# Order of work in an encoder layer on eight cores: the key chain and gates beside the last key products, z and queries inside the recurrence, roots apart from their sums, the second gate in its own tile

## The chip, the cores and the metric

The kernel runs on all 8 cores of one Trainium2 chip. The cores do not exchange anything: each computes 64 of the 512 positions of the output, and repeats what it needs of the others. The metric is the device time of the slowest core, in microseconds; a smaller number is better.

## The reference, cut to what matters

```python
h = rmsnorm(x, norm_mix_g)                       # x (1, 512, 1024)
aq, ak, av, dq, dk, dv, dz, db, da, mq, gates = split(h @ w_in)
y_attn = windowed_gqa(rmsnorm(aq), rmsnorm(ak), av, sink, rel_bias_table)
# gated DeltaNet, both directions, 8 heads of 64, chunks of 64 positions
q, k, v = split(silu(conv5([dq, dk, dv])));  q = l2norm(q) * 64 ** -0.5;  k = l2norm(k)
beta, g = sigmoid(db), -exp(a_log) * softplus(da + dt_bias)
o = gated_delta_rule(q, k, v, g, beta, forward) + gated_delta_rule(..., backward)
y_dn = rmsnorm(o, out_g) * silu(dz)
y_mem = cross_attention(rmsnorm(mq), mem_n @ w_kv)   # 256 memory rows, 4 heads of 128
g_attn, g_dn, g_mem = split(sigmoid(gates))
x = x + (g_attn * (y_attn @ w_a) + g_dn * (y_dn @ w_d) + g_mem * (y_mem @ w_m)) @ w_out
u = conv3(rmsnorm(x) @ w_up) + b
x = x + (silu(u_gate) * u_val) @ w_down              # 2816 wide
```

## The kernel before

Everything is float32. Each engine (PE, ACT, DVE, POOL, and SP for the transfers) walks the same list of steps, `ORDER`, made by `walk_order` (L293 on), and does its own share of each step in that order. So an engine that waits in one step holds up its share of every later step. The steps:

- `x`, `xn`, `mx`, `mxn`: the norm of x and of the memory rows, and their transposes. PE's part of `("mx", m)` waits for `m_scaled`, which DVE's L1827 gives at the end of `("mxn", m)`.
- Products with weights are cut into `piece` steps. A unit of weights is 512 KB, and SP loads units in the order of their use (`load_unit`, L766) into a ring of `RAW_N` = 5 places, to which further areas are added as they fall free (`RAW_MORE`). `dn` (c = 0 to 3 keys, 4 to 7 values), `akv` and `mkv` units are split into a high and a low part first (ACT L1402, DVE L1700). `zq`, `am`, `gate`, `by`, `up` are wide products of eight or four units, two halves each (PE L881, L885); `bap` are the gate columns (L914), `akv` the attention keys and values (L957).
- Product results lie in 4 PSUM banks, `g_bank`, dealt out in order. A product claims all of its banks before its first matmul (`g_claim`): it waits until what lay there four fills earlier has been read. `dn` has 2 fills, `bap` 2, `akv` 4, wide ones 2. Four other banks, `d_bank`, serve transposes and the recurrence.
- A `dn` result is read by ACT (first tap, L1458) and then by DVE (eight more operations, L1773), which frees the banks; then ACT forms `silu_of(c)`.
- The key chain: `nat` (transposes of the keys, evacuated by ACT L1565, squared by POOL L2165), then in `("dnnorm", 0)` the sums (DVE L1863, L1754), the root (ACT L1425), the inverse (L1739) and the scaling of the keys (POOL L2170, DVE L1871); `kT` transposes the keys. The gates: `baT`, `gates_s` (softplus and sigmoid, ACT L1553 to L1558), `gates_a` (DVE L1845 to L1855), after which POOL can start `decs`.
- The query chain: `dqT` transposes q of `zq` (once ACT has read all of `zq`, L1465 to L1468), ACT and DVE form the taps (L1571, L1879), `qsilu`, `qss`, `qn` the norm.
- The recurrence, the "lane": for five slots of two chunks each, `decs`, `dec`, then six levels of an inverse by halves (`levw`, PE L1034, copied by ACT L1642; `levy`, PE L1048 and L1052, read by DVE L2019), `uw`, `mn`, a chain over the seven other places, and the scan. Each `levw` needs a masked copy `nm` from POOL (L2220). The list `fill` (products, attention, memory attention, norms) is dealt out between the lane's steps in proportion to hand-written weights; the last 18 entries are kept for the scan.
- A root: DVE gives a sum (`mean` adds one to `var_made`), ACT's `root` waits for it and takes the square root in place (`sqrt_made`), DVE's `by_root` waits for that. Both shares lie in one step (`anorm`, `mqnorm`, `("mknorm", 1)`); ACT's share is the wait and the root.
- The gates of the three branches are tanh values in the tile `tg` (branches 0 and 1, one after the other) and `tgd` (branch 2). `by` multiplies a branch's product with its gate (DVE L1782). `g_full` counts filled banks in the order of `G_FIRST`, the order in which the products begin.

In the order before, `bap`, all of `zq`, the key chain and the gates come after the last `dn`, then `akv`, `kT`, `dqT` and the lane. Half of the second gate's units come before `("by", 0)` and half behind it.

Of the kernel before, what the change touches and what calls it, by code (L numbers as in the profile page):

```python
# [17 lines left out]
D, SEQ, P = 1024, 512, 128  # L18
# [5 lines left out]
AH, AKV, AD = 8, 2, 64  # L24
# [29 lines left out]
RES_W = 384  # L54
TILES = 5
# [11 lines left out]
RAW_N, HI_N = 5, 3  # L67
# [225 lines left out]
def walk_order():  # L293

    order = [("xn", 0), ("xn", 1), ("x", 0), ("xn", 2), ("x", 1), ("xn", 3), ("x", 2), ("xn", 4), ("x", 3), ("x", 4), ("hown",), ("hkey",)]
    for c in range(8):
        order += pieces("dn", c)
        order += {0: [("bias_a",)], 2: [("mxn", 0)], 3: [("mxn", 1)], 4: [("mx", 0)], 5: [("mx", 1)]}.get(c, [])
    natural = [("nat", 0, t) for t in range(TILES)]
    dq = pieces("zq")  # L300
    order += pieces("bap") + dq[0:2] + [("baT",)] + dq[2:4] + natural[:2] + dq[4:6] + natural[2:4] + dq[6:8] + natural[4:] + dq[8:]
    order += [("gates_s",), ("dnnorm", 0), ("edge_a",)] + pieces("akv") + [("edge_k",), ("gates_a",), ("kT",), ("edge_n",), ("dqT",)]
# [6 lines left out]
    fill += first[0:2] + [("anorm2",)] + first[2:4] + [("mqnorm",)] + first[4:6] + [("mqnorm2",)] + first[6:]  # L309
    fill += others[0:1] + [("mknorm", 0)] + others[1:2] + [("mknorm", 1)] + others[2:4] + [("mknorm", 2)] + others[4:5] + [("qss",)] + others[5:7] + [("qn",)] + others[7:]  # L310

    others = halves("gate", 0) + halves("gate", 1)[:8]
# [5 lines left out]
    fill += by[:4] + [("edge_q",)] + by[4:] + [("edge_m",)] + halves("gate", 1)[8:] + halves("by", 1) + halves("gate", 2)  # L318
# [121 lines left out]
def encoder_layer(nc, W, out, stop=None):  # L440
# [7 lines left out]
    with ctx:  # L448
# [124 lines left out]
        tg = after("tg", [P, 2, RES_W])  # L573
# [91 lines left out]
        ROOTS = {st: i for i, st in enumerate(st for st in ORDER if st[0] in ("xn", "mxn", "dnnorm", "anorm", "mqnorm") or st == ("mknorm", 1))}  # L665
# [720 lines left out]
        def _(act):  # L1386
# [35 lines left out]
            def root(v):  # L1422
# [21 lines left out]
            def product_out(key):  # L1444
# [43 lines left out]
                elif kind == "gate":  # L1488
# [6 lines left out]
                    if b == 1:  # L1495

                        act.wait_ge(*g_freed(G_FIRST[("by", 0)]))
# [820 lines left out]
```

## Time and profile before

| | us |
|---|---|
| median of 3 runs | 477.45 (475.74 to 479.57) |
| the profiled execution, its own time | 478.04 |
| its span, slowest core (core 4) | 476.2 |
| the other cores' spans | 464.8 to 473.1 |
| PE busy / idle in the span | 415.3 / 60.9 |
| DVE, ACT, POOL busy | 211.2, 157.0, 105.6 |
| transfers | 85.07 MB, 54% of the span on the 16 DMA engines |

The span is from the first to the last instruction. PE is the matmul engine, PEld its weight loads, DVE is VectorE, ACT ScalarE, POOL GpSimd. Matmuls are pipelined and their ends are modelled, so a busy PE need not be at its peak. The granted clock is the share of TensorE's full clock that was let through.

### The profile page before, as it was taken

The page shows a single profiled execution, that of the slowest core. Times are in us where ns is not written, and L with a number is a line of the kernel's source. Part 1 is how long each engine was busy: PE and PEld are TensorE (multiplying, and loading weights), DVE is VectorE, ACT ScalarE, POOL GpSimd, SP SyncE. Part 2 cuts the span into 40 slices and gives each one's busy share as a digit, 9 for nine tenths or more (in the row PEclk, how much of TensorE's full clock was granted, in tenths as well). Part 3 has the DMA queues.
Part 4 walks back from the last instruction along what each step waited for, and adds up shares of the span by engine and source line. Part 5 has one row for each costly group of instructions (what it writes and reads, how often), then busy time and mean ns, then how long its engine had stood idle before and what let it go on. Part 6 is the DMA issues. An engine that isn't in the chain of part 4 may idle for free.

```text
span 476.2 us, 14772 instructions; the slowest of 8 cores (464.8 to 476.2 us)
## 1 busy us (share of the span) xinstructions
PE 415.3 (87%) x6582; PEld 269.6 (57%) x6582; DVE 211.2 (44%) x466; ACT 157.0 (33%) x338; POOL 105.6 (22%) x101
## 2 busy tenths in 40 slices
PE   1589999968897879998898997969688889999996
PEld 1489998438454557775556664537444644444531
DVE  1857896136416674741593542145412210333530
ACT  3734872346454333232232131110003121433420
POOL 0250000213522290275554255120000000000000
PEclk9999999998899898999998999989899989999999
DMA  7972222482154122258141129564599989999941
GB/s 218 345 237 90 90 89 68 119 256 90 45 175 138 45 92 63 73 159 255 47 136 45 47 92 295 195 218 140 183 312 332 340 285 329 315 337 341 325 160 23
DMA packets 23705, 85.07 MB, mean 179 GB/s; under 512 B 2627, under 2 KB 3419, under 8 KB 23515
## 3 DMA queue, kind: packets, MB, share of 16 engines
q1 hardware_dynamic: 23643, 84.14, 54.2%
q8 instruction: 52, 0.85, 0.8%
q14 instruction: 10, 0.08, 0.1%
HBM read 83.85 MB, written 0.27 MB: 177 GB/s over the span
## 4 chain that ended last, share of the span: by engine, by line
PE 76%; DVE 10%; issue 6%; ACT 4%; DMA 3%; SPq 0%; DVEq 0%; ACTq 0%
PE g_bank L881 17%; PE g_bank L951 11%; PE g_bank L885 9%; PE d_bank L1034 5%; PE g_bank L961 5%; PE d_bank L1048 4%; PE g_bank L864 4%; PE g_bank L871 3%; PE d_bank L841 2%; DMA xt<-in_xs 2%; PE g_bank L873 2%; PE d_bank L849 1%; DMA raw<-in_stream 1%; DVE sc L1951 1%; PE d_bank L1111 1%
## 5 line engine op out<-in xcount | busy, mean ns | idle before, releaser
L2220 POOL TENSOR_TENSOR nm<-nn,cst 128x512 f32<-128x512 f32 x30 | 41.4, 1380 | 45.3 <-PE d_bank L1034 27.5
L1034 PE MATMUL d_bank<-yx,nm 64*64 64x64 f32 x800 | 30.4, 228 | 11.2 <-issue 6.0
L1034 PEld LDWEIGHTS d_bank<-yx,nm 64*64 64x64 f32 x800 | 27.1, 141 | 22.2 <-issue 19.3
L881 PE MATMUL g_bank<-raw,ho 128*32 128x512 f32 x248 | 35.7, 609 | 1.5 <-DVE dnc L1773 1.1
L2019 DVE TENSOR_TENSOR yx<-yx,d_bank 128x512 f32<-128x512 f32 x24 | 16.4, 685 | 46.0 <-PE d_bank L1052 24.2
L1048 PEld LDWEIGHTS d_bank<-wx,yx 64*64 64x64 f32 x768 | 25.3, 138 | 18.6 <-issue 17.1
L1773 DVE SCALAR_TENSOR_TENSOR dnc<-g_bank,par,dnc 128x270 f32<-128x270 f32 x64 | 28.9, 494 | 14.8 <-ACT dnc L1458 13.9
L1700 DVE TENSOR_TENSOR w_lo<-raw,w_hi 128x1024 fp32r<-128x1024 f32 x18 | 23.1, 1290 | 25.4 <-ACT w_hi L1402 25.4
L1048 PE MATMUL d_bank<-wx,yx 64*64 64x64 f32 x768 | 28.6, 225 | 5.3 <-ACT wx L1642 4.6
L1642 ACT COPY wx<-d_bank 128x512 f32<-128x512 f32 x24 | 14.0, 585 | 53.3 <-PE d_bank L1034 53.3
L951 PE MATMUL g_bank<-hT_hi,w_hi 128*128 128x274 f32 x128 | 27.9, 300 | 1.3 <-DVE hT_lo L1761 1.3
L951 PE MATMUL g_bank<-hT_lo,w_hi 128*128 128x274 f32 x128 | 27.5, 297 | 0.0
L951 PE MATMUL g_bank<-hT_hi,w_lo 128*128 128x274 f32 x128 | 27.4, 296 | 0.0
L2094 DVE SCALAR_TENSOR_TENSOR u_c<-d_bank,par,u_c 128x64 f32<-128x64 f32 x44 | 9.5, 277 | 39.9 <-ACT u_c L1674 39.8
L1052 PE MATMUL d_bank<-yx,wx 64*64 64x64 f32 x640 | 23.7, 223 | 2.0 <-issue 2.0
L1402 ACT CAST w_hi<-raw 128x1024 fp32r<-128x1024 f32 x18 | 18.7, 1047 | 15.5 <-DMA raw<-in_stream 8.1
L841 PE MATMUL d_bank<-cst,xt 128*128 128x128 f32 x40 | 9.8, 428 | 15.9 <-DMA cst<-in_consts 9.7
L951 PEld LDWEIGHTS g_bank<-hT_hi,w_hi 128*128 128x128 f32 x128 | 21.0, 197 | 2.3 <-DVE hT_lo L1761 1.7
L1052 PEld LDWEIGHTS d_bank<-yx,wx 64*64 64x64 f32 x640 | 20.7, 135 | 2.2 <-issue 2.2
L951 PEld LDWEIGHTS g_bank<-hT_lo,w_hi 128*128 128x128 f32 x128 | 21.1, 197 | 0.0
L951 PEld LDWEIGHTS g_bank<-hT_hi,w_lo 128*128 128x128 f32 x128 | 21.1, 196 | 0.0
L885 PE MATMUL g_bank<-raw,he 128*32 128x256 f32 x248 | 20.6, 397 | 0.0
(432 smaller groups left out, 845.8 us busy)
## 6 DMA issues: line engine op xcount, KB each, us to landing
raw<-in_stream SPq DMA_DIRECT2D x67, 512.0 KB, 4.7
raw_more<-in_stream SPq DMA_DIRECT2D x29, 512.0 KB, 8.6
raw_late<-in_stream SPq DMA_DIRECT2D x21, 512.0 KB, 9.4
raw_hi<-in_stream SPq DMA_DIRECT2D x18, 512.0 KB, 8.1
raw_chain<-in_stream SPq DMA_DIRECT2D x9, 512.0 KB, 7.9
xt<-in_xs SPq DMA_DIRECT2D x5, 512.0 KB, 10.1
cst<-in_consts SPq DMA_DIRECT2D x1, 1519.5 KB, 18.5
mx<-in_mem SPq DMA_DIRECT2D x1, 1024.0 KB, 6.8
```

Source lines behind the costliest of these rows:

```text
L841: last = nc.tensor.transpose(bank[:, i * rows:(i + 1) * rows], src, perm)
L864: last = mm(bank[OWN * h + q:OWN * h + q + 32, :], act_[:, kt, q:q + 32], w[:, 512 * h:512 * h + 512], start=first, stop=final)
L881: last = mm(bank[OWN * h + q:OWN * h + q + 32, :], own[:, q:q + 32], w[:, 512 * h:512 * h + 512], start=first, stop=final)
L885: last = mm(beside[32 * j:32 * j + 32, 0:256].rearrange("p (g c) -> p g c", g=2), borders, columns[:, j // 2, j % 2], start=first, stop=final)
L951: last = mm(banks[b][:, 0:BANK_W], w[:, k, :], x_[:, kt, b * BANK_W:(b + 1) * BANK_W], start=start, stop=stop)
L961: last = mm(banks[b][:, :], x_[:, kt, b * P:(b + 1) * P], w[:, k, :], start=start, stop=stop)
L1034: last = mm(bank[half_rows[1 - g], h * CHUNK:(h + 1) * CHUNK], nm[half_rows[g], b, l % 2, h, :], yx[half_rows[g], b, 1, h, :], start=True, ...
L1048: last = mm(banks[0][half_rows[1 - g], cols], yx[r, b, 0, h, :], wx[r, b, h, :], start=True, stop=True)
L1052: last = mm(banks[1][r, cols], wx[r, b, h, :], yx[r, b, 0, h, :], start=True, stop=True)
L1700: v.tensor_tensor(lo_of(u), raw_of(u), hi_of(u).bitcast(F), ALU.subtract).then_inc(lo_made, 1)
L1773: ins = v.scalar_tensor_tensor(y, g_filled(fg + b)[:, j:j + n], param("conv", j * 12 + (c + 4) % 12), y, ALU.mult, ALU.add)
L2220: say(g_.tensor_tensor(nm[:, b, l % 2], nn[:, b], eight(pair_mask(l)), ALU.mult), nm_made)
```

## The change

1. `RAW_N` is 6 instead of 5.
2. In the stage of `dn`, `("mx", 0)` comes behind `dn` 3 and `("mx", 1)` and `bap` behind `dn` 4; `baT` and the first two `nat` behind `dn` 5; the other three `nat`, `gates_s`, a new step `dnsq` (the sums of `dnnorm`) and `gates_a` behind `dn` 6. Behind `dn` 7 come `dnnorm` (root, inverse and scaling), `edge_a`, `akv`, `edge_k`, the first unit of `zq`, `kT`, and the lane.
3. The other seven units of `zq` and `dqT` are at the head of `fill`; `qsilu`, `qss` and `qn` follow within the first three units of `am`.
4. The squares of the attention keys are three steps `akvsq` inside `am`. ACT's roots of `anorm`, `mqnorm` and `mknorm` are steps of their own, `root`, some pieces behind their sums.
5. `tg` has a part for each of the first two gates; all of gate 1 comes before `("by", 0)`, and ACT's wait for `by` 0 at gate 1 is gone.

```diff
-RAW_N, HI_N = 5, 3
+RAW_N, HI_N = 6, 3
...
     natural = [("nat", 0, t) for t in range(TILES)]
+    behind = {0: [("bias_a",)], 2: [("mxn", 0)], 3: [("mxn", 1), ("mx", 0)], 4: [("mx", 1)] + pieces("bap"), 5: [("baT",)] + natural[:2],
+              6: natural[2:] + [("gates_s",), ("dnsq",), ("gates_a",)]}
     for c in range(8):
-        order += pieces("dn", c)
-        order += {0: [("bias_a",)], 2: [("mxn", 0)], 3: [("mxn", 1)], 4: [("mx", 0)], 5: [("mx", 1)]}.get(c, [])
...
+        order += pieces("dn", c) + behind.get(c, [])
+    order += [("dnnorm", 0), ("edge_a",)] + pieces("akv") + [("edge_k",)]
+    wide = halves("zq")
+    order += flat(wide[:2]) + [("kT",), ("edge_n",)]
...
-    small = [("gates_b",)] + [("nat", 1, t) for t in range(TILES)] + [("qsilu",)]
+    small = [("gates_b",)] + [("nat", 1, t) for t in range(TILES)]
+    fill = sum(([a, b] for a, b in zip(wide[2:], small)), []) + wide[2 + len(small):] + [("dqT",)]
     big = halves("am")
-    fill = sum(([a, b] for a, b in zip(big, small)), []) + big[len(small):] + [("anorm",)]
+    squares_a = [("akvsq", kg) for kg in range(3)]
+    fill += big[0:2] + [("qsilu",)] + big[2:4] + [("qss",)] + big[4:6] + [("qn",)] + sum(([a, b] for a, b in zip(big[6:], squares_a)), []) + big[9:] + [("anorm",)]
     first = halves("mkv", 0)
...
+    fill += first[0:2] + [("root", "a")] + first[2:3] + [("anorm2",)] + first[3:4] + [("mqnorm",)] + first[4:6] + [("root", "mq")] + first[6:7] + [("mqnorm2",)] + first[7:]
...
-    others = halves("gate", 0) + halves("gate", 1)[:8]
+    others = halves("gate", 0) + halves("gate", 1)
...
-    fill += by[:4] + [("edge_q",)] + by[4:] + [("edge_m",)] + halves("gate", 1)[8:] + halves("by", 1) + halves("gate", 2)
+    fill += by[:4] + [("edge_q",)] + by[4:] + [("edge_m",)] + halves("by", 1) + halves("gate", 2)
...
-                    if b == 1:
-
-                        act.wait_ge(*g_freed(G_FIRST[("by", 0)]))
-                    for src, dst in zip(wide_filled(fg), parts_of((tgd if b == 2 else tg)[:])):
+                    for src, dst in zip(wide_filled(fg), parts_of(tgd[:] if b == 2 else tg[:, b])):
...
-                elif kind == "anorm":
-                    root(st_a[:, 0:14])
-                elif st == ("mknorm", 1):
-                    root(st_m[:, 0:8])
-                elif kind == "mqnorm":
-                    root(st_m[:, 8:11])
+                elif kind == "root":
+                    root(*{"a": (st_a[:, 0:14], ("anorm",)), "mk": (st_m[:, 0:8], ("mknorm", 1)), "mq": (st_m[:, 8:11], ("mqnorm",))}[a[0]])
...
-                    inverse_root(st_d[:, 0:TILES, :], 1, None, dn_inverse)
+                    mean(st_d[:, 0:TILES, :], 1)
+                elif kind == "dnnorm":
+                    by_root(st_d[:, 0:TILES, :], ("dnsq",), None, dn_inverse)
```

## Rows read from the trace of the kernel before

**Rows 1.** The page's chain that ended last: shares of the span by engine.

```profile
PE 76%; DVE 10%; issue 6%; ACT 4%; DMA 3%; SPq 0%; DVEq 0%; ACTq 0%
```

**Rows 2.** Stages of core 4: busy us of each engine, granted clock, DMA share, GB/s.

```profile
60.00:72.00 12.00, 12.00 (x98) 12.00 (x98) 11.38 (x22) 8.54 (x18) 0.00 (x0) 1.00 0.28 89
...
156.00:168.00 12.00, 11.12 (x212) 8.30 (x213) 6.81 (x12) 5.29 (x8) 3.40 (x3) 0.86 0.16 56
312.00:324.00 12.00, 8.82 (x182) 5.32 (x184) 6.32 (x17) 1.46 (x3) 3.33 (x3) 0.86 0.79 267
432.00:444.00 12.00, 12.00 (x144) 5.03 (x140) 4.36 (x20) 4.15 (x12) 0.00 (x0) 1.00 1.01 333
```

**Rows 3.** The chain in order of time, `dn` stage: start us, us, what.

```profile
36.05 24.71 PE g_bank L951 x192
60.77 0.87 PE d_bank L841 x8
```

**Rows 4.** PE's timeline from `bap` to the lane: start, us, instructions [idle before <-releaser].

```profile
80.83 0.67 PE L914 MATMUL g_bank<-hT_hi,w_ba 128*32 128x274 f32 x8
...
85.88 1.06 PE L881 MATMUL g_bank<-raw,ho 128*32 128x512 f32 x8 [1.15 <-DVE dnc L1773]
...
105.30 0.36 PE L957 MATMUL g_bank<-w_hi,hkey_hi 128*128 128x256 f32 x1 [3.83 <-DVE w_lo L1700]
...
117.07 0.28 PE L1336 MATMUL d_bank<-edge,cst 64*64 64x8 f32 x4 [1.58 <-DVE edge L1973]
...
121.00 1.10 PE L992 MATMUL d_bank<-dec,cst 128*128 128x512 f32 x2 [0.86 <-POOL dec L2201]
...
124.90 0.66 PE L1208 MATMUL d_bank<-g_slot,cst 64*64 64x20 f32 x8 [1.19 <-DVE dqs L1879]
```

**Rows 5.** DVE's timeline, 54 to 125 us.

```profile
54.84 1.28 DVE L1827 SCALAR_TENSOR_TENSOR mx<-mx,st_x,g_mem 128x1024 f32<-128x1024 f32 x1
...
81.90 3.73 DVE L1773 SCALAR_TENSOR_TENSOR dnc<-g_bank,par,dnc 128x270 f32<-128x270 f32 x8 [2.39 <-ACT dnc L1458]
...
105.35 2.46 DVE L1863 TENSOR_REDUCE st_d<-key_squares 128x8 f32<-128x512 f32 x4
...
109.16 0.18 DVE L1734 TENSOR_SCALAR st_d<-st_d 128x40 f32<-128x40 f32 x1
...
121.28 3.57 DVE L1879 SCALAR_TENSOR_TENSOR dqs<-d_bank,par,dqs 128x66 f32<-128x66 f32 x16 [1.83 <-ACT dqs L1571]
```

**Rows 6.** ACT's timeline, 103 to 122 us: `zq`'s evacuation, the gates, the query taps.

```profile
103.93 0.38 ACT L1465 ACTIVATE zs<-g_bank 128x256 f32<-128x256 f32 x1
...
104.62 0.29 ACT L1468 COPY q_n<-g_bank 128x128 f32<-128x128 f32 x1
105.47 0.27 ACT L1554 ACTIVATE sp<-sp 128x80 f32<-128x80 f32 x1 [0.56 <-DVE sp L1842]
105.76 1.28 ACT L1555 ACT_TABLE_LOAD   x1
...
110.45 0.27 ACT L1558 ACTIVATE ba<-ba 128x80 f32<-128x80 f32 x1
```

**Rows 7.** ACT's timeline at the first root in the lane.

```profile
155.94 0.22 ACT L1425 ACTIVATE st_a<-st_a 128x14 f32<-128x14 f32 x1 [3.34 <-DVE st_a L1734]
```

**Rows 8.** PE's timeline at the first two roots in the lane.

```profile
156.88 0.27 PE L1048 MATMUL d_bank<-wx,yx 64*64 64x64 f32 x2 [4.26 <-ACT wx L1642]
...
172.70 1.15 PE L1034 MATMUL d_bank<-yx,nm 64*64 64x64 f32 x32 [0.62 <-DVE yx L2019]
...
176.72 1.15 PE L1034 MATMUL d_bank<-yx,nm 64*64 64x64 f32 x32 [2.20 <-issue]
```

**Rows 9.** POOL's timeline there, the masked copies for `levw`.

```profile
174.30 5.44 POOL L2220 TENSOR_TENSOR nm<-nn,cst 128x512 f32<-128x512 f32 x3
```

**Rows 10.** DVE's timeline at the branch product of the first gate.

```profile
311.61 1.02 DVE L1782 SCALAR_TENSOR_TENSOR merged<-tg,g_bank 128x512 f32<-128x512 f32 x2 [11.59 <-PE g_bank L885]
```

**Rows 11.** PE's timeline just behind that.

```profile
315.18 1.98 PE L1034 MATMUL d_bank<-yx,nm 64*64 64x64 f32 x32 [3.71 <-DVE yx L2019]
```

More of the change, by code:

```diff
@@ L299, in walk_order @@
[L299 to L302, printed above, removed]
+        order += pieces("dn", c) + behind.get(c, [])
+    order += [("dnnorm", 0), ("edge_a",)] + pieces("akv") + [("edge_k",)]
+    wide = halves("zq")
+    order += flat(wide[:2]) + [("kT",), ("edge_n",)]
@@ L572, in encoder_layer @@
         osq = after("osq", [P, 4, T])
-        tg = after("tg", [P, 2, RES_W])
+        tg = after("tg", [P, 2, 2, RES_W])
         here = at_end[0]
@@ L663, in encoder_layer @@
         SIG = {"g_full": g_full, "unit_used": unit_used}
-        ROOTS = {st: i for i, st in enumerate(st for st in ORDER if st[0] in ("xn", "mxn", "dnnorm", "anorm", "mqnorm") or st == ("mknorm", 1))}
+        ROOTS = {st: i for i, st in enumerate(st for st in ORDER if st[0] in ("xn", "mxn", "dnsq", "anorm", "mqnorm") or st == ("mknorm", 1))}
         ROOT_SS = {st: i for i, st in enumerate(st for st in ORDER if st[0] in ("xn", "mxn"))}
@@ L1420, in own_filled, with root @@
                 return own_of(f, cols)
-            def root(v):
+            def root(v, st):
                 act.wait_ge(var_made, ROOTS[st] + 1)
@@ L1532, in _ @@
                     activation(scr[:], xt[:, t, :], ACT.Square, accum_out=st_x[:, t:t + 1]).then_inc(ss_made, 1)
-                    root(st_x[:, t:t + 1])
+                    root(st_x[:, t:t + 1], st)
                 elif kind == "mxn":
@@ L1566, in _ @@
                 elif kind == "dnnorm":
-                    root(st_d[:, 0:TILES, :])
+                    root(st_d[:, 0:TILES, :], ("dnsq",))
                 elif kind == "dqT":
@@ L1856, in _ @@
                     ins.then_inc(slots_made, 1)
-                elif kind == "dnnorm":
+                elif kind == "dnsq":
                     for t in range(TILES):
@@ L1900, in _ @@
                     ins.then_inc(mk_scaled, 1)
+                elif kind == "akvsq":
+                    kg = a[0]
+                    if kg == 0:
+                        link(v.memset(st_a[:], 1.0))
+                    g_evacuated(G_FIRST[("akv",)] + kg)
+                    squares(st_a[:, AH + 2 * kg:AH + 2 * kg + 2], akv_n[:, kg, 0:ATTN_KV], AD, room)
                 elif kind == "anorm":
-                    link(v.memset(st_a[:], 1.0))
                     g_evacuated(G_FIRST[("am",)])
-                    for b in range(3):
-                        g_evacuated(G_FIRST[("akv",)] + b)
                     squares(st_a[:, 0:6], aq_n[:], AD, room)
-                    for kg in range(3):
-                        squares(st_a[:, AH + 2 * kg:AH + 2 * kg + 2], akv_n[:, kg, 0:ATTN_KV], AD, room)
                     mean(st_a[:, 0:14], AD)
```

10 lines of the change are left out of this document (5 added, 5 removed).

## The prediction, made before the change was run

> **What bounds the kernel now.** I read the page first: the chain that ended last lies 76% on PE, 10% on DVE and only 3% on a transfer [rows 1]. So the kernel is bound by PE's own list of instructions, and what can be won is time in which PE stands still, or runs at the lower of its two clocks. Then the stages [rows 2]. In the `dn` stage PE is busy for all 12.00 us of 12, and DVE for 11.38: whatever is put there meets a DVE that is nearly full. In the last third PE is again busy for 12.00 us of 12 while the transfers are at 1.01, and no row of PE's waits there names a transfer, so that part moves as a block with whatever comes ahead of it: an earlier end of the recurrence frees its areas earlier and shifts it unchanged. The stages 156 to 168 and 312 to 324 show a granted clock of 0.86: part of each ran at 1.2 instead of 2.4 GHz, and (1 - 0.86) x 12 = 1.7 us of full clock went missing in each. Both stand right behind a PE gap of about 4 us [rows 8, 11]. So I count 1.7 us with such a gap where the stage shows it.
>
> Then the gaps themselves, in PE's timeline. Between the last `dn` and the lane there are five: 1.15, 3.83, 1.58, 0.86 and 1.19 us, 8.6 us in all [rows 4]. In the lane the ones that this change can reach are 4.26, 0.62, 2.20 [rows 8] and 3.71 us [rows 11].
>
> **The first part: the front, up to the lane.** I follow the clock of the old trace with the new order. One `dn` takes 24.71 / 4 = 6.18 us of PE, one `mx` 0.87 [rows 3].
>
> `mx` 0 behind `dn` 3: PE is there at 36.05 + 3 x 6.18 = 54.6, but DVE ends the scaling that PE waits for at 54.84 + 1.28 = 56.1 [rows 3, 5]. A new gap of **+1.5**.
>
> `bap` and `mx` 1 behind `dn` 4: `dn` 5 claims the banks of `dn` 4. DVE frees the banks of a `dn` 85.88 - 80.83 = 5.05 us after PE is through with it [rows 4]: ACT's taps, then 3.73 us of DVE [rows 5]. Cover is `mx` 0.87 and `bap` 5.05 - 1.15 = 3.90, together 4.77, so 0.3 us of wait takes the place of 1.15: **-0.85**.
>
> The banks of `akv`: this is the largest cost. `akv` has four fills and claims all four banks, which now hold `dn` 6 and `dn` 7 (in the old order: `bap` and `zq`). Nothing of PE's lies between `dn` 7 and `akv`, so at least the 5.05 us of a freeing are bare. And DVE and ACT are late. Count from the end of `dn` 6 on PE, as 0. PE: three `nat`, twelve transposes, by the eight of `mx` in 0.87 us and with their signals some 1.6 [rows 3], then `dn` 7, end at 7.8. DVE: ACT's taps and eight operations to 4.7, a split of `akv`'s weights 1.2 (as many columns as the scaling at 54.84 [rows 5]), the sum of `gates_s` 0.2, so 6.1. `dnsq` takes from 105.35 to 109.34 in the old trace, 4.0 us [rows 5]: 10.1. ACT's share of `gates_s` starts when DVE's sum is there and takes 105.47 to 110.72 = 5.25 us, three table loads included [rows 6]: 11.4. Only then can ACT do the first tap of `dn` 7, and `gates_a` on DVE waits for the same sigmoid and needs an estimated 1.1 us more for its small operations: 12.5. The eight operations of `dn` 7 follow, 3.73, and `akv` starts at 16.4. PE stands 16.4 - 7.8 = 8.6 us. Behind the waiting DVE and ACT everything else of the key chain is queued too, but `akv` itself, 105.30 to 117.07 - 1.58, 10 us [rows 4], covers the root, the inverse and the scaling. Below, the cost is 5.05 (if DVE and ACT were in time), above some 10 (a slower clock or slower POOL squares). I take 8.6, because each term is a row. The old gap of 3.83 ahead of `akv` goes, as its units are loaded and split during `dn`: 8.6 - 3.83 = **+4.8**.
>
> Small ones: `zq` now claims banks of `akv`, which ACT has to read first, +0.5. `edge_k` finds its squares made: -1.58. `decs` waits for POOL behind `kT` with no `dqT` for cover: 1.4 for 0.86, +0.5. The wait of the gate sums for the query taps goes: -1.19. Together **-1.8**. The front comes to +1.5 - 0.85 + 4.8 - 1.8 = **+3.6 us**. The sixth place in the ring costs nothing: one more 512 KB load ahead of constants that PE needs only after `dn` 0, and a transfer share of 0.28 in that stage [rows 2].
>
> At this place a rule of the Trainium skill can be laid beside a row. The row shows an ACT table load of 1.28 us and the next activation right behind it, so that the three switches of the gates fit into 5.25 us [rows 6]. The Trainium skill, "ScalarE: Activation LUTs", section "What ACT_TABLE_LOAD costs", states 1.283 us for the load and 1.38 us of drain with it, 2.66 us for each switch; by that rule the gates would take 4.1 us longer than the row, and the gap ahead of `akv` would be an estimated 12.7 us. The trace agrees on the load and not on the drain, so the sum goes by the row.
>
> **The second part: the lane.** The seven units of `zq` (9 us of PE) are moved, not added, and cost or bring nothing by themselves. The lane's own waits matter.
>
> The query chain is now tight. `dqT` stands right behind the last half of `zq`, and ACT has to read `zq` first: 103.93 to 104.91, 1.0 us, and some 0.4 us of signals and half a piece [rows 6]: +1.4 (2.7 if a table load of 1.28 falls into it). Between `dqT` and `qss` the planner puts two halves of `am`, `levw`, `levy` and two more, about 4.8 us of PE. The chain needs DVE's taps, 3.57 [rows 5], and on ACT taps, silu and square, by the 0.27 to 0.38 of its small operations [rows 6] some 1.9 for the larger ones, and signals: 5.9. So +1.1 (0 to 2.4). Together **+2.5 us**.
>
> The root of `anorm`: ACT waited 3.34 us in it for DVE's sums [rows 7], with the copy `wx` queued behind, and PE stood 4.26 us for that copy [rows 8]. With the root some pieces behind the sum, the sum is there: **-4.26**, and **-1.7** for the clock of 156 to 168 [rows 2]. The table load that the root needs stays, in ACT's idle time. The root of `mqnorm` in the same way: **-0.62** [rows 8]. The 2.20 us right behind it I do not count: PE waited there until POOL's second long copy was done [rows 9], and POOL's work stays; nothing excludes a gain of 2.20 and 1.7 of clock, if POOL was late only because ACT was.
>
> The second gate: the product `by` 0 stands ahead of the second half of gate 1 in PE's list, but DVE waited until 311.61, 11.59 us, for a piece of PE's [rows 10]. The reason is in the code, which makes it the last piece of gate 1: `g_full` counts banks in the order of their first piece, and gate 1 had begun before `by` 0 and ended behind it. Everything of the lane on DVE was queued behind that wait, and PE stood 3.71 us [rows 11]. With gate 1 whole ahead of `by` 0 this goes: **-3.71**, and **-1.7** of clock at 312 to 324 [rows 2]. The lane comes to 2.5 - 4.26 - 1.7 - 0.62 - 3.71 - 1.7 = **-9.5 us**. `mknorm`'s root and the DVE squares in three parts had cover of products before and have it after: 0.
>
> **Sum.** +3.6 - 9.5 = -5.9 us. The profiled execution took 478.04 us with a span of 476.2; it would take 472.1. The median of the runs is 0.6 lower, 477.45, so the forecast is **471.6 us**, 1.2% less.
>
> **The rivals.** (A) My sum, roughly 469 to 474 us: chance 0.45; two thirds of it below the bound of 472.7.
>
> (B) The lane gives more. POOL was late only because ACT was, so 2.2 + 1.7 us go too, and DVE meets `dn` 7 in time (5.05 for 8.6): 471.6 - 3.9 - 3.5 = 464.2. For it speaks that the recurrence has more products between its steps than before; against it that every row of the gates' chain is a wait on something measured. Chance 0.23.
>
> (C) Half of the lane's 12.0 us comes back as waits on POOL's copies, as one such wait of 2.20 stood right behind the removed one [rows 8, 9]: 471.6 + 6.0 = 477.6. Chance 0.18.
>
> (D) The gates' chain on ACT is longer than its row, as table switches fall between other functions: three more loads of 1.28 [rows 6] are +3.8, 475.4. The rule on the drain above would do this, with 4.1 for 3.8. Chance 0.04, as the trace bears it out so little.
>
> (E) Slower than before: the recurrence's own latency is the bound in the lane, not the order of ACT's queue. Then all of 4.26 + 0.62 + 3.71 and the 3.4 of clock return at the next step, and the costs remain: 477.45 + 3.6 + 2.5 = 483.6. It decides from the point where 10.7 of the 12.0 us return. Against it: the two waits of 3.34 and 11.59 us are of ACT and DVE on things that the lane doesn't need. Chance 0.10.
>
> **How the numbers follow.** About 1% is what a measurement of this kernel can tell from no change, 4.8 us. Faster by over 1%: 0.30 of A, all of B, a share of what is unnamed, 0.57. Within 1%: 0.15 of A, C, D, the rest to 0.32. Slower: E and 0.01, 0.11. The range that should hold 8 in 10 leaves out the outer part of B and E and the end of C: 465 to 478.
>
> **What would show the steps right or wrong.** In the new profile: a PE gap of about 8.6 us ahead of the first L957, released by DVE's L1773, with ACT busy on the gates' loads until just before; small gaps at `dqT` and `qss`; no wait of ACT at L1425 for a DVE sum in the lane; no DVE wait near 11 us at L1782; `decs` some 6 us earlier than 121.0. I am wrong if the gap ahead of `akv` is over 12 us, if new waits on L2220 appear where the removed ones were, or if the end of the lane doesn't move.

## The result: 2.3% slower, and the profile after

| | before | after |
|---|---|---|
| median of the runs beside each other | 477.95 us | 492.61 us |
| profiled execution, its span | 478.04 us, 476.2 us | 489.01 us, 487.1 us |
| ratio after to before | | 1.023, 95% interval 1.016 to 1.031 |

Forecast was 471.6 us with a range of 465 to 478; the kernel is some 11 us slower than before. In some executions of this 8-core program the cores of one die run at a lower granted clock and the time is longer; the ratios, and the times given below without the word median, leave such executions out where nothing else is said, so a plain median can lie above what its ratio says.

The page of the profile after, its chain that ended last, the line that answers [rows 1]:

```profile
PE 76%; issue 8%; DVE 8%; ACT 4%; DMA 2%; POOL 1%; SPq 0%; DVEq 0%; POOLq 0%; ACTq 0%
```

PE's own list is still the bound; what grew is the time in which it stands. The stages of core 2, the slowest (columns as in [rows 2]), with the three stages that hold something new:

```profile
60.00:72.00 12.00, 11.88 (x128) 9.82 (x127) 11.06 (x20) 9.31 (x20) 0.00 (x0) 1.00 0.12 45
104.00:116.00 12.00, 11.28 (x87) 10.13 (x87) 5.09 (x9) 1.18 (x5) 3.90 (x3) 0.83 0.24 86
156.00:168.00 12.00, 9.05 (x224) 5.21 (x222) 10.02 (x15) 4.06 (x8) 9.53 (x9) 1.00 0.57 199
228.00:240.00 12.00, 8.23 (x170) 5.07 (x164) 1.53 (x4) 2.35 (x3) 7.62 (x6) 0.72 0.59 179
288.00:300.00 12.00, 7.64 (x92) 5.45 (x93) 5.56 (x7) 1.34 (x4) 7.19 (x7) 0.57 0.12 44
312.00:324.00 12.00, 8.44 (x219) 5.19 (x211) 2.71 (x6) 1.84 (x4) 1.28 (x1) 1.00 1.01 321
432.00:444.00 12.00, 12.00 (x151) 5.15 (x146) 4.41 (x21) 4.17 (x12) 0.00 (x0) 1.00 0.99 343
```

The two stages at 0.86 of [rows 2] are at 1.00 now, as forecast. In their place stand 0.83, 0.72 and 0.57. The last third is a block as before. PE's timeline of core 2, the rows behind the larger gaps (start, us, instruction, [idle before <- releaser]; line numbers are up to 4 apart from those of before, as L957 became L960, L1034 became L1037, L992 became L995):

```profile
57.73 0.44 PE L844 MATMUL d_bank<-cst,mx 128*128 128x128 f32 x2 [1.54 <-DVE mx L1823]
...
101.93 0.55 PE L960 MATMUL g_bank<-w_hi,hkey_hi 128*128 128x256 f32 x1 [9.59 <-DVE dnc L1769]
...
119.42 1.10 PE L995 MATMUL d_bank<-dec,cst 128*128 128x512 f32 x2 [1.36 <-POOL dec L2200]
...
141.15 0.44 PE L852 MATMUL d_bank<-cst,q_n 128*128 128x128 f32 x2 [1.11 <-ACT q_n L1471]
...
167.87 0.33 PE L1037 MATMUL d_bank<-yx,nm 64*64 64x64 f32 x4 [2.95 <-issue]
...
204.45 0.61 PE L1025 MATMUL d_bank<-nm,cst 64*64 64x512 f32 x1 [1.65 <-POOL nm L2219]
...
211.29 0.92 PE L1037 MATMUL d_bank<-yx,nm 64*64 64x64 f32 x24 [2.10 <-issue]
...
232.09 0.69 PE L852 MATMUL d_bank<-cst,mq_n 128*128 128x128 f32 x2 [3.50 <-issue]
...
292.36 0.92 PE L1272 MATMUL d_bank<-cst,sc 66*128 66x66 f32 x6 [5.43 <-DVE sc L1950]
```

The first four are the forecast's gaps, at 1.54, 9.59, 1.36 and 1.11 us for 1.5, 8.6, 1.4 and 1.4; the fourth is the wait of `dqT` for ACT. The other five were forecast in no sum, and all lie in the lane. The gaps that the change was to remove there ([rows 8], 4.26; [rows 11], 3.71) have no answering row. The waits called "issue" ahead of `levw` (2.95 and 2.10 here) are waits for POOL. Each of them over 0.5 us, before and after and on every core, ends 0.1 us after one of POOL's masked copies `nm` has ended. They are 5.9 us in all on the mean of the cores, before and after, so they alone are no loss against the kernel before.

An account over all eight cores shows the sizes. Each number is a mean over the cores of one profiled execution, in us, worked out from PE's instructions: when the first `dn` (L951 of before), `akv` (L957), `decs` (L992) and the scan's product (L1128) start, how long PE idles between its instructions, and the granted clock's shortfall, (1 - granted) x time. The names in brackets are those of the experiments below.

| kernel | `dn` to `decs` | `decs` to scan | PE idle, front / lane | clock short, front / lane | end |
|---|---|---|---|---|---|
| before | 94.4 | 215.7 | 7.4 / 24.4 | 2.1 / 9.6 | 470.0 |
| roots and gates only (b_roots_gate) | 93.8 | 207.6 | 7.3 / 19.4 | 1.9 / 6.2 | 461.2 |
| and the new front (f_front) | 99.5 | 206.7 | 12.8 / 17.7 | 5.8 / 6.6 | 466.1 |
| and the queries moved, no new deal (q_insert) | 90.4 | 214.3 | 13.3 / 18.2 | 5.8 / 3.8 | 465.4 |
| after (all, and a new deal) | 90.4 | 228.3 | 13.3 / 27.4 | 5.7 / 11.3 | 479.0 |

"Deal" here is how the entries of `fill` are laid between the lane's steps. The time from `dn` to `decs` is 9 us shorter, and the lane 9 us longer, where the seven units of `zq` stand in the lane. The clock's shortfall is counted over the whole stretch, gaps included; what of it lies in a gap costs nothing.

### The profile page after: what moved, and what is told of

Read it like the earlier page. It is cut to its first block, busy times and chain, and to the rows that moved or that the text cites. A ratio compares the mean times of both kernels' runs of the same rounds, so it can differ in the third digit from the quotient of the medians.

```text
span 487.1 us, 14776 instructions; the slowest of 8 cores (472.0 to 487.1 us)
## 1 busy us (share of the span) xinstructions
PE 415.5 (85%) x6582; PEld 271.5 (56%) x6582; DVE 213.9 (44%) x466; ACT 160.0 (33%) x341; POOL 105.7 (22%) x101
## 4 chain that ended last, share of the span: by engine, by line
PE 76%; issue 8%; DVE 8%; ACT 4%; DMA 2%; POOL 1%; SPq 0%; DVEq 0%; POOLq 0%; ACTq 0%
PE g_bank L884 16%; PE g_bank L888 9%; PE g_bank L954 8%; PE d_bank L1037 6%; PE g_bank L964 4%; PE g_bank L867 4%; PE d_bank L1051 4%; PE g_bank L874 3%; PE d_bank L844 3%; PE g_bank L960 2%; DMA xt<-in_xs 2%; PE g_bank L876 2%; PE d_bank L852 2%; DVE dnc L1769 1%; PE d_bank L1029 1%
## 5 line engine op out<-in xcount | busy, mean ns | idle before, releaser
L2219 POOL TENSOR_TENSOR nm<-nn,cst 128x512 f32<-128x512 f32 x30 | 39.6, 1322 | 55.2 <-PE d_bank L1037 33.4
L1037 PEld LDWEIGHTS d_bank<-yx,nm 64*64 64x64 f32 x800 | 27.3, 143 | 21.1 <-issue 21.0
L1037 PE MATMUL d_bank<-yx,nm 64*64 64x64 f32 x800 | 30.7, 230 | 6.6 <-issue 5.8
L1696 DVE TENSOR_TENSOR w_lo<-raw,w_hi 128x1024 fp32r<-128x1024 f32 x18 | 26.8, 1493 | 8.7 <-ACT w_hi L1405 8.7
L954 PE MATMUL g_bank<-hT_hi,w_lo 128*128 128x274 f32 x128 | 27.4, 296 | 0.0
```

What stands on the lines that cost most here:

```text
L954: last = mm(banks[b][:, 0:BANK_W], w[:, k, :], x_[:, kt, b * BANK_W:(b + 1) * BANK_W], start=start, stop=stop)
L1037: last = mm(bank[half_rows[1 - g], h * CHUNK:(h + 1) * CHUNK], nm[half_rows[g], b, l % 2, h, :], yx[half_rows[g], b, 1, h, :], start=True, ...
L1696: v.tensor_tensor(lo_of(u), raw_of(u), hi_of(u).bitcast(F), ALU.subtract).then_inc(lo_made, 1)
L2219: say(g_.tensor_tensor(nm[:, b, l % 2], nn[:, b], eight(pair_mask(l)), ALU.mult), nm_made)
```

## The experiments

**One part alone on the old front.** The first run gives each root of the lane a step of its own and makes the squares in three; the new steps weigh nothing, so the dealing stays but for places shifted by one or two (`qss` also stands one product earlier):

```diff
-    return WEIGHTS.get(st[0], 0.4)
+    return 0 if st[0] in ("root", "akvsq") else WEIGHTS.get(st[0], 0.4)
...
-    fill += first[0:2] + [("anorm2",)] + first[2:4] + [("mqnorm",)] + first[4:6] + [("mqnorm2",)] + first[6:]
+    fill += first[0:2] + [("root", "a")] + first[2:3] + [("anorm2",)] + first[3:4] + [("mqnorm",)] + first[4:6] + [("root", "mq")] + first[6:7] + [("mqnorm2",)] + first[7:]
```

> The kernel before with one part of the change alone: the three square roots of the lane are steps of their own a piece or two behind their sums, and the squares of the keys' and values' norm are made in three steps. Front, queries and gates stay as before; the planner gives the new steps no weight, so the rest of the lane is dealt as before but for places shifted by one or two. Theory I (the forecast's): the PE gaps of 4.26 and 0.62 us and 1.7 us of clock go and stay gone, 477.5 - 6.6 = 471 us. Theory II (the lane is bound by the latency of its own steps on DVE and POOL): the gaps come back at the next step, 476 to 478. Theory III (a step of DVE that falls beside POOL's products takes several times as long, so any shift of places makes and removes gaps of 2 to 5 us by chance of the place): between 472 and 480, with the gap at the removed place gone and at least one new gap over 2 us that ends on POOL's products or on a DVE step beside them.

Measured: 470.75 us median, ratio 0.990 (0.984 to 0.995), 5 us less by the ratio. The forecast of this part was -6.6. The gaps of 4.26 and 0.62 us are gone, and in their place PE waits once for a masked copy of POOL, on every core (core 0):

```profile
163.48 1.00 PE L1023 MATMUL d_bank<-nm,cst 64*64 64x512 f32 x1 [2.05 <-POOL nm L2218]
```

The same wait of 2.05 us stands at this place in b_roots_gate and q_insert below, which are dealt alike. In the changed kernel it is not there; one of 1.65 us stands a slot later, at 204 us. On core 0 the stage 156 to 168 is still at a granted 0.86.

The second run is the gates alone (`tg` in two parts, gate 1 whole ahead of `by` 0, ACT's wait gone):

```diff
-    others = halves("gate", 0) + halves("gate", 1)[:8]
+    others = halves("gate", 0) + halves("gate", 1)
...
-    fill += by[:4] + [("edge_q",)] + by[4:] + [("edge_m",)] + halves("gate", 1)[8:] + halves("by", 1) + halves("gate", 2)
+    fill += by[:4] + [("edge_q",)] + by[4:] + [("edge_m",)] + halves("by", 1) + halves("gate", 2)
```

> The kernel before with one part of the change alone: the gates' tile in two parts and the second gate whole ahead of the first product `by` 0. Theory I (the forecast's): the 11.6 us wait of DVE and the PE gap of 3.71 us with 1.7 us of clock go, 472 us. Theory II (latency of the lane's steps): 476 to 478. Theory III (places): the 3.71 us gap gone, another gap over 2 us may stand elsewhere behind place 244 of the order, 470 to 480.

Measured: 475.3 us median, ratio 0.997 (0.993 to 1.001): not to be told from no change. PE's waits of core 4 from 124 to 352 us (line waited for: us in total, times, longest us):

```profile
PE d_bank L1034 <- issue: 8.6, 4, 5.2
PE d_bank L1048 <- ACT wx L1639: 4.6, 2, 4.2
PE d_bank L1048 <- issue: 3.3, 3, 2.7
```

and in the same view of the kernel before:

```profile
PE d_bank L1034 <- issue: 6.0, 4, 2.2
...
PE d_bank L1034 <- DVE yx L2019: 4.3, 2, 3.7
```

The 3.71 us of [rows 11] are gone. The edit changes 25 places of the order, all from place 244 on. The 2.7 us wait ahead of `levy`, at 315 us, is behind that place and is new; on the mean of the cores this group grew from 0.5 to 2.1 us, which is over half of what was removed. The 5.2 us ahead of `levw`, again a wait for `nm`, is not the edit's doing: it stands at 230 us, ahead of the first changed place, and is between nothing and 5.2 us on the eight cores, with a mean of 6.0 us for the whole group against 5.9 before. In the means over the cores of the one profiled execution the edit gains 2.8 us.

Both parts together:

> Both parts above on the front of before: that is the whole change without its front and without the queries in the lane. Theory I: the two gains add, 466 us, and the whole loss of the change sits in its front and in what the moved queries do to the lane. Theory II: 476 to 478. Theory III: the sum of the two runs before it, within 2 us, only if the gaps that they make lie at different places.

Measured: 466.95 us median, ratio 0.982 (0.977 to 0.987), 8.7 us less by the ratio. This is three quarters of the lane part of the forecast (-12.0 without the query chain), and the interval ends at 11. The loss of the change must then come with its front, or with what else it does to the lane: the queries in it, the query norm's earlier place, and a weight of 0.4 that the planner gives each new step (`root`, `akvsq`) in the changed kernel and not here.

**The roots put back into the changed kernel.** Each root again right behind its sums, the squares in one step:

```diff
-    fill += first[0:2] + [("root", "a")] + first[2:3] + [("anorm2",)] + first[3:4] + [("mqnorm",)] + first[4:6] + [("root", "mq")] + first[6:7] + [("mqnorm2",)] + first[7:]
+    fill += [("root", "a")] + first[0:2] + [("anorm2",)] + first[2:4] + [("mqnorm",), ("root", "mq")] + first[4:6] + [("mqnorm2",)] + first[6:]
```

> The changed kernel with one part undone: each of the three roots right behind its sums again, the squares of the keys' and values' norm in one step at the sums; front, queries in the lane and gates as changed. Theory I: the waits of ACT in the root come back and the time is 489 + 5 to 7 = 494 to 496 us. Theory II: no difference, 488 to 490. Theory III: the steps behind the roots fall at other places, so the gap of 5.4 us ahead of the second attention product and the half clock behind it may be gone; the time is anywhere from 484 to 494 and a gap over 4 us stands only where a DVE step runs beside POOL's products.

Measured: 486.1 and 486.9 us, the changed kernel 486.9 to 491.0. The predicted loss of 5 to 7 us is not there: in the new deal ACT's wait for the sums is 4.3 us in two (core 5), and PE's waits for `wx` are 0.4 us at most (core 1). The 5.4 us gap at the second attention product stands. What the edit gains depends on the deal around it.

**The new front alone.** The order up to the lane as changed, but all of `zq` and `dqT` behind `akv`; the lane dealt exactly as in b_roots_gate (against the changed kernel):

```diff
-    order += [("dnnorm", 0), ("edge_a",)] + pieces("akv") + [("edge_k",)]
-    wide = halves("zq")
-    order += flat(wide[:2]) + [("kT",), ("edge_n",)]
+    order += [("dnnorm", 0), ("edge_a",)] + pieces("akv") + [("edge_k",)] + pieces("zq") + [("kT",), ("edge_n",), ("dqT",)]
```

> The new front alone, added to the roots and gates part: the order up to the lane is that of the changed kernel (gates beside dn 7, bap between dn 4 and dn 5), but all of `zq` and `dqT` stand behind akv and ahead of the lane, and the lane is dealt exactly as in the run with roots and gates on the old front (466.95 us). Theory F (the loss sits in the bare claim of akv's banks): the PE gap of some 9.5 us ahead of akv and a granted clock near 0.87 behind it stay, 467 + 6 (gaps) + 2 to 4 (clock) = 475 to 477 us. Theory Q (the loss is the queries in the lane): 467 to 470. The forecast had +3.6 for the whole front, so 470.6.

Measured: 472.7 to 475.2 us, ratio 0.993 (0.988 to 0.998); against b_roots_gate's 0.982 the front costs 1.15% of 477 us, 5.5 us. That lies between the two theories. The forecast's terms for this order give 4.3, because `dqT` still stands ahead of the lane and two terms of the 3.6 fall away (the +0.5 at `decs` and the -1.19). PE's waits and two stages of core 0:

```profile
PE g_bank L954 <- DVE dnc L1763: 9.6, 1, 9.6
...
96.00:104.00 8.00, 1.12 (x5) 1.16 (x6) 5.30 (x18) 5.86 (x13) 0.00 (x0) 0.51 0.01 4
104.00:116.00 12.00, 11.28 (x97) 10.08 (x99) 5.09 (x9) 3.39 (x7) 3.90 (x3) 0.90 0.28 86
```

The lower clock begins inside the wait, where it costs nothing, and its last part lies on `akv`'s products: (1 - 0.90) x 12 = 1.2 us here, (1 - 0.83) x 12 = 2.0 us in the changed kernel.

What makes the wait 9.6 us long can be read on ACT and DVE of the changed kernel's core 2:

```profile
91.56 0.27 ACT L1554 ACTIVATE sp<-sp 128x80 f32<-128x80 f32 x1 [2.59 <-DVE sp L1838]
...
96.54 0.27 ACT L1558 ACTIVATE ba<-ba 128x80 f32<-128x80 f32 x1
```

```profile
89.54 1.84 DVE L1696 TENSOR_TENSOR w_lo<-raw,w_hi 128x1024 fp32r<-128x1024 f32 x1
91.30 0.23 DVE L1838 TENSOR_TENSOR sp<-ba,par 128x80 f32<-128x80 f32 x1
91.45 2.45 DVE L1859 TENSOR_REDUCE st_d<-key_squares 128x8 f32<-128x512 f32 x4
...
97.96 3.72 DVE L1769 SCALAR_TENSOR_TENSOR dnc<-g_bank,par,dnc 128x270 f32<-128x270 f32 x8
```

ACT's chain of gate functions is 96.81 - 91.56 = 5.25 us, exactly the row it was taken from [rows 6]; DVE's eight operations are 3.72; `dn` 7 had left PE at 101.93 - 9.59 = 92.3. The gap is 1.0 us over its forecast, and 0.6 of that is the split of 1.84 us, which runs beside POOL and was booked at 1.2. The next run takes the gates' work behind `dn` 7:

```diff
-              6: natural[2:] + [("gates_s",), ("dnsq",), ("gates_a",)]}
+              6: natural[2:]}
...
+    order += [("gates_s",), ("dnsq",), ("gates_a",), ("dnnorm", 0), ("edge_a",)] + pieces("akv") + [("edge_k",)]
```

> The changed kernel with the gates' sums, the key squares and the gates' decays behind dn 7 in place of ahead of it, all else as changed. If ACT's 5.25 us of gate functions and DVE's 4 us of squares are what is late at the claim of akv's banks, the gap of 9.6 us shrinks to the bare freeing of a dn, about 5.05 us, and the half clock behind it to one short stretch: 489 - 4.5 - 1.7 to 3.4 = 481 to 483 us, less what comes back where the first decays are late (they are needed at the first step of the lane, some 2 us of it). If the gap is something else, it stays at 9 to 10 us and the time at 489.

Measured: 480.4 us once, and 492 to 498 us in three executions with a lower clock on some cores. The trace is of one of those, 494.0 us; its core 1 was at a granted 0.95:

```profile
PE g_bank L959 <- DVE dnc L1768: 5.0, 1, 5.0
```

5.0 us is the bare freeing of a `dn`'s banks, the lower bound that the forecast gave. A wait of 1.6 us for `edge` comes back, and on the mean of the cores `decs` is 3.6 us nearer to the first `dn` than in the changed kernel. The time can't be told closely, the gap can.

**The queries in the lane, on the old front.** The other half: from the first unit of `zq` on the order is that of the changed kernel to the last place.

```diff
-    order += [("dnnorm", 0), ("edge_a",)] + pieces("akv") + [("edge_k",)]
...
+    order += pieces("bap") + [("baT",)] + natural + [("gates_s",), ("dnsq",), ("dnnorm", 0), ("edge_a",)] + pieces("akv") + [("edge_k",), ("gates_a",)]
     wide = halves("zq")
     order += flat(wide[:2]) + [("kT",), ("edge_n",)]
```

> The other half: the old front without seven of the eight units of `zq`, and from the first unit of zq on the order of the changed kernel to the last place, so the queries lie in the lane. In the traces the lane of the changed kernel has 8.0 us more of PE gaps and 5.1 us of lost clock more than the run with roots and gates alone. Theory Q: they are made by the queries in the lane and stay, 467 + 8 + 2.5 to 5 = 477.5 to 480 us. Theory F: 467 to 470, the lane's gaps came from the front's lateness and are not there. The forecast had +2.5 for the query chain, so 469.5.

Measured: 488.7 to 493.0 us, ratio 1.033 (1.026 to 1.039). In every one of its executions some cores were at 0.90 to 0.91 of the clock, so this ratio can't be laid beside the others; the waits can. On the two cores at 0.955 in the profiled execution the ends are at 472.4 and 480.1 us, for a mean of 466.1 of f_front. PE's waits of core 3, one of them, 124 to 352 us:

```profile
PE d_bank L1035 <- issue: 5.8, 3, 3.0
PE d_bank L1270 <- DVE sc L1948: 5.4, 1, 5.4
PE d_bank L850 <- issue: 4.1, 1, 4.1
PE d_bank L1023 <- POOL nm L2217: 1.7, 1, 1.7
```

They are the changed kernel's lane gaps one by one, on another front. So they belong to the lane's order, which is the same to the last place, and not to the front.

**Are they the queries' cost, or the deal's?** One run keeps f_front's order and moves only seven units of `zq` and `dqT` from ahead of the lane's first step to right behind it:

```diff
+    late = pieces("zq")[2:]
+    order = [st for st in order if st not in late and st != ("dqT",)]
+    at = order.index(("decs", 1)) + 1
+    order[at:at] = late + [("dqT",)]
```

> The queries in the lane without dealing the lane anew: the order of the run with the new front and the old place of the queries (473.8 us), in which only seven units of `zq` and `dqT` are moved, from ahead of the lane's first step to right behind it. All later steps keep their order and their neighbours. If the queries' own chain costs the 12 us of the lane, some of it shows here: 476 to 486 us. If the loss came because the planner, with nine more us of products to deal, put every later step of the lane beside another neighbour, nothing of it is left here: 472 to 475 us, and the gaps ahead of the second attention product (5.4 us) and of the transposes of the memory queries (3.5 us) are not there.

Measured: 470.8 to 474.2 us, ratio 0.989 (0.982 to 0.996), against 0.993 of f_front: the units of `zq` and `dqT`, moved as a block, cost nothing. PE's waits of core 5, 124 to 352 us:

```profile
PE d_bank L1035 <- issue: 2.7, 2, 1.6
PE d_bank L1049 <- issue: 2.5, 2, 2.2
PE d_bank L1023 <- POOL nm L2217: 2.1, 1, 2.1
...
PE d_bank L1270 <- DVE sc L1948: 1.7, 2, 1.0
```

and the same view of the changed kernel, core 2:

```profile
PE d_bank L1037 <- issue: 5.8, 3, 3.0
PE d_bank L1272 <- DVE sc L1950: 5.4, 1, 5.4
PE d_bank L852 <- issue: 3.5, 1, 3.5
```

By the ratios the changed kernel is 3.4% of 477 us, 16 us, above q_insert; by the means over the cores 13.5 us, of which PE's idle time in the lane is 9.2. The scaling at L1272 is 3.8 of that, the waits called "issue" ahead of `levw` 3.2 and the transposes of the memory queries (L852) 3.2; smaller waits came and went. The clock's shortfall in PE's busy time is 5.6 us larger. The work is the same, and the front too. What differs is the place at which each step of lane, attention and norms stands. Three things make that difference together, and no run parts them: the units of `zq` in the planner's list, the query norm's steps, which the change puts earlier, and the weight of the new steps.

The opposite test takes the order of b_roots_gate and deals the same work anew. `BURST` counts entries of `fill`, products and small steps alike: with 12, eight halves of a product stand between `decs` and the first `levw`, with 14 nine, with 24 sixteen. First twelve entries more, then two:

```diff
-BURST = 12
+BURST = 24
```

> Another deal and nothing else: the kernel with roots and gates on the old front (466.95 us), in which 24 products in place of 12 are dealt at once behind the first decay, so that all the others meet the lane's steps twelve places earlier. No work is added or moved across the lane's ends. If what a deal does to the neighbours is worth many us by itself, this moves the time by 4 us or more, as the changed kernel's lane lost 12: 471 to 480. If the deal as such is nearly neutral, 465 to 469.

Measured: 481.55 us median, ratio 1.010 (1.007 to 1.013), against 0.982: **13.5 us for a shift of twelve places**, past the worse end of what was expected. Such a shift also leaves fewer products for the later steps: 50.7 us for 55.9, by the planner's weights, between the first `levw` and the scan. Then `BURST = 14`, which leaves 55.0:

> The kernel with roots and gates on the old front, with 14 products in the burst in place of 12, so the deal shifts by two places; nothing else. If the deal's harm grows with the shift, 466 to 469 us, a sixth of the 14 us that a shift of twelve cost. If single neighbours decide, a shift of two can already cost or give 3 us or more: 463 to 475.

Measured: 475.85 us median, ratio 0.999 (0.994 to 1.003), against 0.982: **8 us for a shift of two places**, slightly past the worse end of what was expected. It undid the whole gain of the two edits. By the means over the cores it is 4.6 us; the slowest core, which sets the time, lost more. PE's waits of its core 4, 124 to 352 us; none of the three was above 0.4 us on that core in b_roots_gate, and they are of this size on all cores:

```profile
PE d_bank L1023 <- DVE yx L2014: 3.6, 1, 3.6
PE d_bank L1049 <- ACT wx L1636: 2.8, 3, 2.1
PE d_bank L1035 <- DVE yx L2014: 2.6, 2, 2.2
```

Is it the share of products for each step? The changed kernel with `BURST = 26`, so that later steps have the old share:

> The changed kernel with one number changed: 26 products in place of 12 are dealt at once behind the first decay, which are the moved 14 halves of `zq` and the old 12. The products left for each later step of the lane are then as many as in the kernel before. If the larger share for each step made the lane's 9 us of gaps, nearly all go: 489 - 8 to 12 = 477 to 481 us, with the front's 6 to 8 us still in it. If it is only a matter of neighbours, the time is anywhere between 478 and 492, and the gap of 5.4 us may move to another place.

Measured: 487.1 and 490.7 us, as the changed kernel. By the planner's weights 57.2 us of products now stand between the first `levw` and the scan, where the changed kernel has 64.1 and q_insert, at 470.8 to 474.2 us, has 55.9. So the share is not the cause; other gaps came in place of the old (core 3):

```profile
PE d_bank L1037 <- issue: 6.4, 2, 5.6
PE d_bank L1272 <- DVE sc L1950: 5.2, 2, 4.9
```

**The largest single gap, taken apart.** The 5.43 us at L1272 end with DVE's scaling of the attention's exponentials. DVE's timeline of core 2, the scaling of the first and of the second group, and POOL's at the second:

```profile
260.51 1.27 DVE L1950 TENSOR_SCALAR sc<-sc,st_s 66x322 f32<-66x322 f32 x4
...
288.14 4.17 DVE L1950 TENSOR_SCALAR sc<-sc,st_s 66x322 f32<-66x322 f32 x4
```

```profile
286.60 2.63 POOL L2219 TENSOR_TENSOR nm<-nn,cst 128x512 f32<-128x512 f32 x2 [1.72 <-DVE nn L2001]
289.31 1.04 POOL L2225 TENSOR_TENSOR dec<-dn_nat,e_in 128x512 f32<-128x512 f32 x1
```

The same four instructions take three times as long while POOL works, 2.9 us more. That is over half of the 5.43; the rest would stand without POOL. The first run moves the four scalings to ACT:

```diff
-                    for i in range(4):
-                        ins = v.tensor_scalar(sc[:, i, :], sc[:, i, :], st_s[0:T, 4, i:i + 1], None, ALU.mult)
...
+                elif kind == "attn_d":
+                    act.wait_ge(attn_inv, a[0] + 1)
+                    for i in range(4):
+                        ins = activation(sc[:, i, :], sc[:, i, :], ACT.Identity, scale=st_s[0:T, 4, i:i + 1])
```

> The changed kernel with one step taken off DVE: the four scalings of a group of the attention by the inverse of its sum are made by ACT (four copies with a scale of each row, 66x322), in place of DVE's four that took 4.17 us beside POOL's products and 1.27 us alone. Theory III (such a collision makes the 5.4 us gap ahead of the second attention product, and the gap the 10 us at half clock): the gap and 5.1 us of lost clock go, 489 - 4 to 8 = 481 to 485 us. Theory II (the latency of the lane's steps is the bound and the gap comes back at the next step): 487 to 490.

Measured: 486.8 and 487.5 us (the ratio of 1.028, 1.017 to 1.039, also holds one of 493.45 us with cores at 0.90). No gain that can be measured; the gap shrank to 3.2 us only:

```profile
PE d_bank L1272 <- ACT sc L1613: 3.2, 1, 3.2
```

The second leaves the scaling and moves the product that waits for it four pieces later:

```diff
+    for st in (("attn_o", 1), ("attn_p", 1)):
+        at = order.index(st)
+        order.pop(at)
+        ahead = [i for i in range(at, len(order)) if order[i][0] == "piece"][3]
+        order.insert(ahead + 1, st)
```

> The changed kernel with one neighbour changed: the product of the second attention group and its output stand four pieces later on every engine, so that DVE's scaling beside POOL's products has cover. If the gap of 5.4 us and the half clock behind it are the price of this one neighbour, both go: 489 - 5.4 - 2.5 to 5 = 478.6 to 481 us. If the lane's own latency is the bound, the gap returns at the next step of the lane: 487 to 490.

Measured: 484.6 and 486.8 us, ratio 1.017 (1.008 to 1.026), against 1.023: perhaps 3 us, where 8 to 10 were expected if it were the cause. The gap is gone, and PE's waits in 270 to 305 us of core 6 are now

```profile
PE d_bank L1042 <- POOL nm L2224: 2.8, 1, 2.8
PE d_bank L1030 <- POOL nm L2224: 1.1, 1, 1.1
```

so 3.9 of 5.4 us stand at the next steps of the recurrence, which wait for the same POOL work. The collision is one of several gaps, not the cause of the whole loss in the lane.

**A version that is faster.** Roots and gates apart, gates beside the last key products, but all of `zq` between `dn` 7 and `akv` as cover for the claim of the banks, and the lane dealt as in b_roots_gate:

```diff
+    order += pieces("zq") + [("dnnorm", 0), ("edge_a",)] + pieces("akv") + [("edge_k",)] + [("kT",), ("edge_n",), ("dqT",)]
```

> A candidate: roots and gates apart on a front that keeps the gates beside the last key products but puts all of `zq` between dn 7 and akv, as cover for the claim of akv's banks (10 us of products for a wait of 9.6); the lane is dealt as in the run of 466.95 us. If the bare claim of the banks and the half clock behind it are the front's loss, both go and the decays come earlier: 461 to 465 us. If DVE and ACT are what is late in any case, the wait only moves to the claim by `zq` of the banks of dn 6, or to the first decay: 467 to 472.

Measured: 467.15 us median, the lower end of the second theory, ratio 0.979 (0.972 to 0.985). It can't be told from b_roots_gate by the time; the mean end over the cores is 458.5 for 461.2 us. The wait that replaced the bare claim, core 1:

```profile
PE g_bank L954 <- DVE w_lo L1690: 5.0, 1, 5.0
...
103.03 1.04 ACT L1399 CAST w_hi<-raw 128x1024 fp32r<-128x1024 f32 x1 [1.43 <-DMA raw<-in_stream]
```

`zq` uses up a 512 KB unit every 1.3 us (seven in 9 us), and behind it `akv`'s weights come late: a load is the next limit there.

## Why the prediction was wrong, step by step

- **`mx` 0, +1.5:** 1.54 measured. **`decs`, 1.4:** 1.36. **`zq`'s claim, +0.5:** 0.7. The gap at `dn` 5 and the one at `edge_k` are gone. Right. `decs` starts 3.8 us earlier on the mean of the cores (117.4 for 121.2), where some 6 were forecast; the next two items have the difference.
- **The claim of `akv`'s banks, +4.8:** the gap was 9.59 for 8.6; with the removed 3.83 that is 5.8. The mechanism and its parts (5.25 on ACT, 3.72 on DVE) were as told; the split took 1.84 us for 1.2, and ACT's chain started later with it. f_gates_late gives the bare 5.0.
- **The front's sum:** 5.7 us by the means (f_front against b_roots_gate, 99.5 for 93.8) for the 4.3 that the terms give for that order. One us is the claim. The clock is the term left out: 1.7 us were booked for each removed 4 us gap, and none for a new one of 8.6. Over the whole front its shortfall while PE worked rose by 0.8 us (1.8 to 2.6).
- **The roots, -4.26 - 0.62 - 1.7:** -5.0 (interval about -7.7 to -2.4), within the noise of the sum. Not in every step: the two gaps went, and a new wait of 2.05 us for POOL's `nm` came, while the 2.20 us that were not counted [rows 8] are gone on some cores and not on others.
- **The second gate, -3.71 - 1.7:** DVE's wait of 11.59 us and the gap are gone, yet alone the edit gave 1.4 us, which can't be told from nothing; 1.6 us came back ahead of `levy`. Both edits together gave 8.7 of 12.0.
- **The query chain, +2.5:** in the changed kernel 1.11 us at `dqT` for 1.4 and 0.2 at `qss` for 1.1. The mechanism was right and the second term too large.
- **The step that failed:** the sum of the lane, -9.5. Behind "The lane's own waits matter" it adds the waits that the old trace has, and puts every wait that a new order can make at nothing. The sentence ahead of it, that the seven units of `zq` "are moved, not added, and cost or bring nothing by themselves", is true of the block (q_insert) and hides that they also pass through the planner's list. With them, the new steps' weights and the query norm's places, almost every step from there to the scan got another neighbour. That is worth 13.5 to 16 us here, more than all named terms together. Two new deals with no change of the work cost 8 and 13.5 us.
- **The rivals:** C was nearest in kind. Its sign, a new wait on POOL's copies where the removed ones were, is there with 2.05 us in b_roots. But waits for `nm`, those called "issue" among them, are on the mean of the cores 5.6 us before, 6.8 in b_roots_gate, 4.5 in q_insert and 7.5 after, so they are 3 us of the 9.2 between the last two. The larger new gaps, at L1272 and L852, are others. E, the slow side, had a time of 483.6 but the wrong reason: the recurrence's latency did not take the gains back, since b_roots_gate kept three quarters of them. The fault of the chances is the same as of the sum: a new deal of the whole lane was given no price and no chance.

Open: why b_roots_gate's deal is good. Four other deals (the changed kernel's, its `BURST = 26`, and the two shifts) all cost 8 us or more against a kernel with its deal and the same front, but no view explains that in one mechanism, and four are few. All four also put more products ahead of the first `levw` than it does; q_insert has the most there (14.3 us by the planner's weights) and is fast, so that alone is not it, but for the two shifts no run parts it from the neighbours. Also open is what "issue" is in the 3.50 us at L852: in the trace one fetch of instructions starts 1 us into the gap, while the transfers' share in 224 to 232 us is 0.98, but no run was made that moves it.

## What to carry to other kernels

Where a planner deals work by weight, price an edit in two parts: the edit itself, and the new deal that it causes. The second was the larger here, could not be read from the old trace, and should widen the forecast or be avoided: give new steps no weight, or insert moved work as a block, and compare the orders for steps that changed neighbours before believing any sum. And book the clock for a gap that you make as you book it for one that you remove.

## What the runs showed of the hardware

DVE and POOL slow each other in some pairs and not in others. Worked out over all cores of the changed kernel's trace, by whether POOL was busy for most of the instruction: the scaling `sc<-sc` (66x322, one input from SBUF) takes 0.38 us alone (32 cases) and 0.77 to 1.27, mean 1.10, beside POOL (32); the split `w_lo<-raw,w_hi` (both inputs from SBUF) 1.22 alone (72) and 1.79 (40); the sum `sc<-d_bank,bias` (one input from PSUM) 0.48 in both, and the reduction of `sc` 1.48 with POOL busy for most of it and 1.49 with POOL busy for a part. POOL's `nn<-cst,e_gl` goes from 0.61 alone to 1.48 at most. I had priced DVE operations from single rows, without looking at what POOL did beside them.

The Trainium skill, "SBUF — State Buffer", section "Who interferes with whom", says that DVE and GpSimd share a pair of ports, that a DVE instruction in a two-port mode (which a `tensor_scalar` can enter) contends with GpSimd, that one with two inputs from SBUF contends with a GpSimd instruction that reads SBUF, and that the second to come is blocked. The trace agrees on which are slowed: the scaling and the split are, the sum with an input from PSUM and the reduction aren't.
